# A hybrid decoder block: the second score matmul over 64 rows instead of 128, and GpSimd's pooling without its wait for the first scores

## The edit

Four things change. The low part of k is kept in one tile `kT_lo` of 512 columns, where head 0 has rows 0 to 63 and head 1 rows 64 to 127, and no zeros are needed: their memsets and the wait on `k_zeroed` go. The second score matmul takes only the 64 rows of its head, from q's high part and from `kT_lo`. GpSimd no longer waits for `s_full` 2 before the pooling chain. `sum_b` moves to 109 KB, and `kT_lo` lies at 114 KB.

```diff
-    sum_b = at("sum_b", 104, [2, POOL_PAD + SEQ])
+    sum_b = at("sum_b", 109, [2, POOL_PAD + SEQ])
...
-    k_lo2 = at("k_lo2", 112, [2, SEQ], F32R)
+    kT_lo = at("kT_lo", 114, [SEQ], F32R)
...
             pool.wait_ge(pads_done, 2)
             pool.wait_ge(acc_act, 4)
-
-            pool.wait_ge(s_full, 2)
             n = POOL_PAD + SEQ
...
-            for head in range(2):
-
-                dve.memset(k_lo2[HEAD_ROWS[1 - head], head, :].bitcast(F32), 0.0).then_inc(k_zeroed, 1)
...
-                                dst, part = k_lo2[rows, head, :], k_hi2[rows, head, :]
+                                dst, part = kT_lo[rows, :], k_hi2[rows, head, :]
...
-                q = slice(qt * P, qt * P + P)
+                rows, q = slice(HEAD * head, HEAD * head + HEAD), slice(qt * P, qt * P + P)
...
                 pe.matmul(bank[3 + i % 2][:, 0:w], q_parts[:, head, q], k_hi2[:, head, 0:w], start=True, stop=False)
-                pe.matmul(bank[3 + i % 2][:, 0:w], q_parts[:, head, q], k_lo2[:, head, 0:w], start=False, stop=True)\
+                pe.matmul(bank[3 + i % 2][:, 0:w], q_parts[rows, head, q], kT_lo[rows, 0:w], start=False, stop=True)\
                   .then_inc(s_full, 1)
...
-            pe.wait_ge(k_zeroed, 2)
             with pe.Fori(0, PAIRS - 1) as p:
                 pair_steps(p, False)
```

More of the change, by code:

```diff
@@ L176, in build @@
         h_hi_done, h_lo_done = sem("h_hi_done"), sem("h_lo_done")
-        acc_act, acc_dve, qk_hi, k_zeroed = sem("acc_act"), sem("acc_dve"), sem("qk_hi"), sem("k_zeroed")
+        acc_act, acc_dve, qk_hi = sem("acc_act"), sem("acc_dve"), sem("qk_hi")
         s_full, s_read, exp_done, inv_done, p_ready = (
```

## The program it belongs to

```python
h = rms_norm(x, pre_mix_g)
q, k, v, u_pool, u_conv, g_logits = split(h @ w_in)
attn = moba_attention(heads(q), heads(k), heads(v), rel_bias) @ w_attn_o   # 8 heads of 64
pool = pool_mixer(u_pool, w_pool_g, pool_scale) @ w_pool_o                 # windows 2, 4, 8, 16
conv = conv_module(u_conv, w_dw, b_dw, conv_ln_g, conv_ln_b) @ w_conv_o    # GLU, 31 taps, LayerNorm
gates = sigmoid(g_logits + b_gate)
x = x + rms_norm((gates[0]*attn + gates[1]*pool + gates[2]*conv) @ w_out, post_mix_g)
f = (silu(gt) * up) @ w_ffn_out        # gt, up = split(rms_norm(x, pre_ffn_g) @ w_ffn_in)
x = x + rms_norm(f, post_ffn_g)
```

## The kernel as it stood

| | |
|---|---|
| device time, median of 3 executions | 746.31 us (746.16 to 747.17) |
| profiled execution, its own time | 747.17 us |
| its span | 745.4 us |
| mean granted TensorE clock | 0.996 of 2.4 GHz |
| VectorE, ScalarE, GpSimd busy | 52%, 36%, 8% of the span |
| GpSimd's pooling chain | 66.5 to 87.8 us |
| first score of pair 0, last of pair 3 | 65.7 us, 263.2 us |

### Its profile

The page is one execution under the profiler, slowest core; times in us unless marked ns, Lnnn a source line. Parts: engine busy times, 40 slices in busy tenths (PEclk is TensorE's granted clock), DMA queues, the critical chain, the costliest instruction groups (busy, mean ns, idle before and its releaser), DMA issues.

```text
span 745.4 us, 9259 instructions
## 1 busy us (share of the span) xinstructions
PE 725.5 (97%) x3362; PEld 604.8 (81%) x3362; DVE 387.8 (52%) x579; ACT 270.4 (36%) x430; POOL 62.3 (8%) x73
## 2 busy tenths in 40 slices
PE   5999999999999999998999999999999999999996
PEld 4787788888888888886898888888888888888885
DVE  5448778578576556894545434343443433123124
ACT  6323544544546463243424232232323222123211
POOL 2004600000000002740100000000000000000001
PEclk9999999999999999999999999999999999999999
DMA  7342232232231314238114332323333232332303
GB/s 237 115 141 58 86 113 84 84 113 84 84 113 56 114 57 141 85 115 253 57 29 142 93 105 85 113 85 94 103 91 106 84 112 85 102 96 91 108 28 113
DMA packets 110456, 75.60 MB, mean 101 GB/s; under 512 B 2995, under 2 KB 99251, under 8 KB 110428
## 3 DMA queue, kind: packets, MB, share of 16 engines
q1 hardware_dynamic: 110412, 75.20, 33.4%
q10 hardware_dynamic: 16, 0.02, 0.0%
HBM read 73.10 MB, written 2.12 MB: 101 GB/s over the span
## 4 chain that ended last, share of the span: by engine, by line
PE 92%; DVE 3%; DMA 1%; issue 1%; ACT 1%; POOL 0%; DVEq 0%; POOLq 0%; ACTq 0%
PE bank L1044 29%; PE bank L1045 29%; PE bank L1046 29%; PE bank L1095 1%; DMA raw<-in_w_out_dram 1%; DVE wo_lo L673 1%; PE bank L1062 1%; PE bank L1112 1%; PE bank L1085 1%; PE bank L1111 1%; PE bank L1086 1%; DVE mix L918 0%; DVE conv_acc L738 0%; DMA x_tok<-in_x_dram 0%; PE bank L1239 0%
## 5 line engine op out<-in xcount | busy, mean ns | idle before, releaser
L1044 PE MATMUL bank<-h_hi,w_hi 128*128 128x512 f32 (+1 forms) x712 | 274.0, 385 | 1.8 <-DVE h_lo L701 1.8
L1046 PE MATMUL bank<-h_hi,w_lo 128*128 128x512 f32 (+1 forms) x712 | 272.1, 382 | 0.0
L1045 PE MATMUL bank<-h_lo,w_hi 128*128 128x512 f32 (+1 forms) x712 | 272.0, 382 | 0.0
L673 DVE TENSOR_TENSOR w_lo<-raw,w_hi 128x1024 fp32r<-128x1024 f32 x116 | 147.6, 1273 | 149.5 <-ACT w_hi L406 139.8
L406 ACT ACTIVATE w_hi<-raw 128x1024 fp32r<-128x1024 f32 x108 | 113.9, 1055 | 162.6 <-PE bank L1046 162.4
L1044 PEld LDWEIGHTS bank<-h_hi,w_hi 128*128 128x128 f32 x712 | 133.9, 188 | 27.4 <-issue 2.2
L1046 PEld LDWEIGHTS bank<-h_hi,w_lo 128*128 128x128 f32 x712 | 133.8, 188 | 26.4
L1045 PEld LDWEIGHTS bank<-h_lo,w_hi 128*128 128x128 f32 x712 | 133.9, 188 | 24.8
L1044 PE MATMUL bank<-w_hi,f_hi 128*128 128x512 f32 x176 | 68.5, 389 | 0.0
L1045 PE MATMUL bank<-w_lo,f_hi 128*128 128x512 f32 x176 | 68.5, 389 | 0.0
L1046 PE MATMUL bank<-w_hi,f_lo 128*128 128x512 f32 x176 | 68.5, 389 | 0.0
(11 more groups left out here) (155 smaller groups left out, 656.5 us busy)
## 6 DMA issues: line engine op xcount, KB each, us to landing
raw<-in_w_ffn_in_dram SPq DMA_DIRECT2D x44, 512.0 KB, 3.8
raw<-in_w_in_dram SPq DMA_DIRECT2D x42, 512.0 KB, 3.9
raw<-in_w_ffn_out_dram SPq DMA_DIRECT2D x22, 512.0 KB, 3.8
raw<-in_w_branch_dram SPq DMA_DIRECT2D x8, 512.0 KB, 3.6
raw<-in_w_out_dram SPq DMA_DIRECT2D x8, 512.0 KB, 3.8
x_tok<-in_x_dram SPq DMA_DIRECT2D x4, 512.0 KB, 5.0
bias_h<-bias_scratch SPq DMA_DIRECT2D x4, 512.0 KB, 5.2
x<-in_x_dram SPq DMA_DIRECT2D x2, 1024.0 KB, 7.8
```

What stands on the lines that cost most here:

```text
L673: dve.tensor_tensor(dst, src_hi[0], src_hi[1], ALU.subtract).then_inc(lo_done, 1)
L1044: pe.matmul(dst, a_hi, b_hi, start=start, stop=False)
L1045: pe.matmul(dst, a_hi, b_lo, start=False, stop=False)
L1046: return pe.matmul(dst, a_lo, b_hi, start=False, stop=stop)
```

## Forecast, written ahead of the run

TensorE, busy 97% of the span, was taken as the bound. Shape changes 11.2 us, less 0.7 overlap, plus 1.9 for GpSimd made 12.4 us, so the median becomes 758.7 us; 80% range 748 to 763.

## Timing with the edit

New time over old: 1.0156, so slower.

The changed kernel takes 757.46 us (median of 4 executions, 757.25 to 758.25) against 746.52 us for the kernel before (746.16 to 747.17). Between these medians lie 10.9 us, or 1.5%. The ratio from more executions (27 of the changed kernel, 756.68 to 760.80 us) is 1.0156, with a 95% interval of 1.0142 to 1.0171, which would be 11.6 us. The changed kernel is slower by about 11 us either way. The forecast was 758.7 us.

The account below looks back on a forecast made before the run.

Parts of the forecast that it names:

- What bounds the kernel: TensorE, busy 97% of the span; time saved on other engines counts only where TensorE waits for it.
- Memsets, k_zeroed, addresses: Dropping two early memsets and the wait on k_zeroed, and moving sum_b and kT_lo: worth 0.
- The narrow matmul: 64 shape changes in score matmuls, four per two-score group: 0.64 or 0.76 us a group, 2.8 a pair, 11.2 in all.
- 0.19 us for a change: TensorE's pause plus exposed weight load per array-shape change, read from the bias matmuls; bounds 0 to 0.25 us.
- rival 1: Score matmuls: changing shape is free, only the GpSimd part is left; 748.2 us, at most 751; chance 0.22.
- GpSimd: Pooling chain starts 16 us earlier, delays VectorE in pair 0: 4.3 us new TensorE waits against 2.6 old.
- wait 1.3 us again for the second logit: Pair 0: second logit at 76.3, TensorE there at 75.0, so it waits 1.3 us more and resumes near 78.3.
- net term of +1.9 us: GpSimd's earlier chain, pair 0: new waits less old ones, about +1.9 us; bounds -2.6 to +3.5.
- The sum: Whole kernel: 11.2 - 0.7 + 1.9 = 12.4 us slower, median 758.7 us.
- overlap of 0.7 us in pair 0: First two score groups: 0.7 of their 1.4 us shape-change cost lies beside the longer wait for VectorE.
- Rivals 1 and 2: Both take shape changes as free; the second also has GpSimd's new waits equal the old: 746.3 us; chances 0.22, 0.07.
- Rival 3: Shape changes free, VectorE's 4.0 us slack before pair 0's k split swallows GpSimd's delay: faster, 743.7 us; chance 0.05.

Follow-up runs that it names:

- narrow_grouped: narrow_only with the four score matmuls of two scores reordered, both full ones first, then both 64-row ones: 751.41 us, ratio 1.0083 to the kernel before.
- late_pool: The kernel before, with GpSimd's pooling chain waiting for s_read 2 (second logit of pair 0) instead of s_full 2: 741.49 us, ratio 0.9959.
- gp_only: The kernel before with GpSimd's wait for s_full 2 taken out and nothing else: 747.20 us, ratio 1.0024.
- split_pool: The kernel before with GpSimd's chain cut: first four additions released by acc_act 4, other eight instructions waiting for s_read 2: 742.33 us, ratio 0.9958.
- narrow_late: The changed kernel with GpSimd's chain waiting for s_read 2, the second logit of pair 0: 753.76 us, ratio 1.0104 to the kernel before.
- wide_more: late_pool with each score's first, full matmul issued three times, 64 more full matmuls: 753.20 us, ratio 1.0093 to the kernel before.
- narrow_only: The changed kernel with GpSimd's wait for s_full 2 put back: 754.22 us, ratio 1.0118 to the kernel before.

## Looking back

### Why the prediction was right

**What bounds the kernel.** Right: TensorE's busy time and the span grew together.

**Memsets, k_zeroed, addresses.** Charged at nothing. They were not tried alone. In after, TensorE waits 7.5 us for the x tiles, 7.1 of them at once, where it waited 7.3; nothing there points to a cost.

**The narrow matmul.** Right, and this carries the result. Predicted 0.64 and 0.76 us a group more, measured 0.57 and 0.69; predicted 2.8 us a pair, measured 2.79. The agreement of the last two is closer than the working deserves: the 0.19 us for a change that the earlier trace rows gave is 0.14 to 0.17 within the groups, which makes 2.5 us a pair, and 0.3 us a pair that the prediction had not set down apart are lost behind the groups. That the two cancel is luck. The bias matmuls' pause was thus not peculiar to their 8 columns, which was rival 1's hope. The Trainium skill's sentence that a change of tiling mode drains TensorE ("TensorEngine Tiling (Array Packing)", Key Properties) agrees with narrow_grouped, where halving the changes takes half of the excess away in one group (0.57 to 0.28 us) and more in the other (0.69 to 0.29).

**GpSimd.** The stop was right almost to the figure: k split predicted at 68.6, found at 68.74, stop 3.0 us in both. One step missed: I had TensorE wait 1.3 us again for the second logit. In after it does not. The second logit is done at 77.0 us, and the halved clock made TensorE slow enough to arrive after it, at 78.73; that cost more than the wait would have (unit j = 4 starts at 80.62, forecast near 78.3 with the shape changes left out, 79 with them). I had kept the clock for the range only, at 1.7 us; it cost about 3.0. And the old place was undervalued: it cost 3.3 us, not 2.6 (late_pool). These two slips work against each other. The net term of +1.9 us is 3.1 + 3.0 - 3.3 = 2.8 us in the trace of after and 2.5 us in that of gp_only; between the medians of gp_only and before it is 1.4 us.

**The sum.** 12.4 us forecast, 10.9 measured. Up to the end of the pairs the sum was too low: 12.4 us forecast, 13.9 found. The net term for GpSimd was 0.9 us too small, and the overlap of 0.7 us in pair 0 did not take place, because the second wait, beside which it was to lie, was not there. Behind the pairs the sum was too high: I carried the halved clock of the profiled execution's output projection over to the changed kernel unchanged. It is in before's profile and not in after's, and makes most of the 2.1 us that come back there, which the prediction had at nothing. These misses cancel in part, and that the total came within 1.3 us of the time is luck to that extent.

**Rivals.** Rival 1 (748.2 us) would have been gp_only's time, 747.2. Rivals 1 and 2 fall as a whole, since the groups did not keep their length. Rival 3's mechanism is real, in a smaller dose: split_pool shows that 4.0 us are swallowed. The whole chain brings 7 us, and so stops TensorE.

What stays open is why the clock was halved for 6.8 us behind the stop in after and for 3.4 us in gp_only, with a stop of the same length. The length of the wait does not settle it elsewhere either: at the output projection the profile of narrow_late has a wait of 2.5 us with the full clock behind it (granted 1.00 from 354.6 to 361.4 us), and that of wide_more one of 1.8 us with a halved stretch behind it (0.52 from 353.4 to 356.8 us).

### What to carry to other kernels

Zero rows that keep every matmul in one shape can be cheaper than a matmul over only the rows that matter: each change between 128 and 64 rows cost 0.14 to 0.17 us here, so count the changes, not the rows, and if narrow matmuls are needed put them side by side. Elementwise work on GpSimd that nobody waits for still has a place in time: beside it VectorE's instructions with two SBUF operands took up to three times as long here (a tap 2.43 us instead of 0.75), so release it where the work behind VectorE has more slack than the stretch (one changed semaphore was worth 3 to 4 us here). And look again after any other change: longer matmul groups moved another w_lo under it in narrow_late. Before trusting a difference of two microseconds, look for a stretch at half clock in either profile.

### What the runs showed of the hardware

A wait can cost more than the profile's row for it: 3.3 us for two waits that read 1.7 and 0.9.

The kernel before has two levels of time. Of the 19 executions of the first set, nine with a mean granted clock of 0.998 or more took 743.6 to 745.5 us and ten with 0.996 or less took 745.8 to 747.3; late_pool likewise took 741.1 to 741.5 us (five) and 742.9 to 743.6 (three). At either level late_pool is some 3 us ahead. The profile of before, at 747.17 us, has its halved stretch behind the 2.3 us wait for wo_lo. The profile of late_pool has a wait of 1.7 us there and no halved stretch in the pairs or behind them until the last microseconds.

The clock also fell without a long stop: narrow_only has 3.4 us at 1.2 GHz in pair 0 after waits of just 0.2 and 0.3 us and eight changes of shape within ten microseconds (window of narrow_only).

```profile
75.20:78.70 3.50, 3.50 (x10) 2.67 (x10) 3.50 (x11) 2.16 (x8) 3.31 (x3) 0.51 0.16 42
```
